# Moving the opening's modulation turns ahead of the ninth row tile in a one-core flow-matching step

### Which function is being tuned?

```python
mod = silu(c) @ w_ada + b_ada                    # one vector for the latent, one for the context tokens
shift1, scale1, gate1, shift2, scale2, gate2 = jnp.split(mod, 6, axis=-1)
h = rms_norm(x, norm_g[0]) * (1 + scale1) + shift1
z = h @ w_in                                     # then the mixers, w_out, and a SwiGLU network
```

### Which lines change?

The turns of blocks 0 and 1 move from behind units 10 and 11 to a place between the eighth and the ninth tile, and the two units that ran there run behind the ninth tile. Units 14 and 15 and the turn of block 2 move behind the first group of `first_unit`'s first half; the turn of block 3 moves from there to behind the second group. ScalarE copies the ninth tile out after its first pass over group 0, and the rows of blocks 2 and 3 after groups 0 and 1. VectorE's first modulation no longer waits for the tiles; each group waits for its own three. The first weight block is loaded four units sooner.

```diff
--- before.py
+++ after.py
@@ -108,7 +108,6 @@
 SQUARE_AT, OUT_AT = (59, 60, 61, 63), (60, 61, 62, 64)
 E2_TAIL = KT - 3
 ROW_BANK = (7, 4, 6)
-ADA_TURNS = (2 * ADA_G + 2, 2 * ADA_G + 3, 3 * ADA_G + 3)
 ADA_ORDER = (0, 2, 1, 3)
 START_LOADS = 2
 CHAIN = (1, 0, 2)
@@ -784,7 +783,7 @@
                 if count == 32:
                     sp.wait_ge(landed, 16)
                 sp.dma_start(place, w_ada[ADA_G * ada_block(n // ADA_G) + n % ADA_G]).then_inc(landed, 16)
-                if n == ADA_FIRST - 3:
+                if n == 2 * ADA_G + 1:
                     for half in range(2):
                         r = slice(512 * half, 512 * half + 512)
                         sp.dma_start(raw[:, 0, r], w_stream[0, :, r]).then_inc(s_raw[0], 16)
@@ -985,13 +984,6 @@
             def ada_first(n):
                 blk = n // ADA_G
                 ada_unit(n, n, n % ADA_G, blk % 2, blk - 1 if blk >= 2 else None)
-                if n in ADA_TURNS:
-                    done = ADA_TURNS.index(n)
-                    if done == 0:
-                        pe.wait_ge(s_padd, 2 * (LAT // P) - 1)
-                    elif done == 2:
-                        pe.wait_ge(s_modc, 1)
-                    ada_turn(done, done % 2)
 
             def start():
                 for c in range(3):
@@ -1001,7 +993,11 @@
                     x_tile(c)
                     if c + 3 < LAT // P:
                         spread_row(c + 3)
-                    for _ in range(2 if c >= 2 else 0):
+                    if c == NT - 2:
+                        pe.wait_ge(s_padd, 2 * (LAT // P) - 1)
+                        for blk in range(2):
+                            ada_turn(blk, blk)
+                    for _ in range(2 if 2 <= c < NT - 2 else 0):
                         if n == 0:
                             pe.wait_ge(s_cpad, 1)
                             pe.wait_ge(s_early, 32)
@@ -1009,7 +1005,7 @@
                             pe.wait_ge(s_padd, 2 * 5 + 1)
                         ada_first(n)
                         n += 1
-                for n in range(n, ADA_FIRST):
+                for n in range(n, ADA_FIRST - 2):
                     ada_first(n)
 
             def z_part(zi, zi0, shift, b, first=False):
@@ -1040,6 +1036,11 @@
                         if half:
                             m.then_inc(s_unit if b == NG - 1 else s_zmm, 3 if b == NG - 1 else 1)
                         elif b == 0:
+                            for n in range(ADA_FIRST - 2, ADA_FIRST):
+                                ada_first(n)
+                            pe.wait_ge(s_modc, 1)
+                            ada_turn(ADA_FIRST // ADA_G - 2, 0)
+                        elif b == 1:
                             ada_turn(ADA_FIRST // ADA_G - 1, 1)
 
             def z_unit(zi, zi0, first, i):
@@ -1524,12 +1525,9 @@
                         ada_out(0, ADA_G - 1)
                     elif c == 7:
                         ada_out(1, 2 * ADA_G - 1)
-                x_out(NT - 1)
-                ada_out(2, 3 * ADA_G - 1)
                 split(ADA_FIRST, ADA_FIRST)
                 act.wait_ge(s_padd, 2 * (LAT // P))
                 act.wait_ge(s_prow, LAT // P)
-                act.wait_ge(s_xn, 2 * NT)
                 for half in range(2):
                     if half:
                         act.wait_ge(s_mod, 1)
@@ -1538,15 +1536,18 @@
                     for g in range(NG):
                         r = slice(g * GW, (g + 1) * GW)
                         k = KH * half + 2
+                        act.wait_ge(s_xn, 2 * NT // NG * (g + 1))
                         for a, b, col in halves(g):
                             x = xn[:, k, g * GW + a:g * GW + b]
                             act.activation(x, x, ACT.Identity, bias=mod[:, k, col:col + 1],
                                            scale=A1[:, k, col:col + 1]).then_inc(s_cpad, 1)
+                        if half == 0 and g == 0:
+                            x_out(NT - 1)
                         for k in range(KH * half, KH * half + KH):
                             h_full_ready(act, g, k)
                             act.copy(h_hi[:, k, r], xn[:, k, r]).then_inc(s_hh, 1)
-                        if half == 0 and g == 0:
-                            ada_out(3, 4 * ADA_G - 1)
+                        if half == 0 and g < 2:
+                            ada_out(2 + g, (3 + g) * ADA_G - 1)
 
             def z_evac(zi, zi0, shift, b, scale=1.0, func=ACT.Copy, by_residue=False):
 
@@ -2661,7 +2662,6 @@
                     if c + 1 < LAT // P:
                         add_pos(c + 1)
                     x_norm(c)
-                dve.wait_ge(s_xn, 2 * NT)
                 modulation(0)
                 dve.wait_ge(s_modc, 2)
                 order = [(g, k) for half in range(2) for g in range(NG) for k in range(KH * half, KH * half + KH)]
@@ -2670,6 +2670,7 @@
                         modulation(1)
                         dve.wait_ge(s_mod, 1)
                     if i < len(order) and order[i][1] % KH == 0:
+                        dve.wait_ge(s_xn, 2 * NT // NG * (order[i][0] + 1))
                         h_full(dve, order[i][0], order[i][1], s_hf)
                     if i == 2:
                         split(ADA_FIRST, ADA_FIRST, 0)
@@ -2698,13 +2699,13 @@
             pieces = k_dft[F_UNITS + LAT // P]
             pool.dma_start(pos_row[:], pieces[0:6 * POS_ROWS].rearrange("(a q) n -> a (q n)", a=6)).then_inc(s_pos, 16)
             pool.dma_start(sel[:], pieces[6 * POS_ROWS, 0:6 * P].rearrange("(a p) -> a p", a=6)).then_inc(s_pos, 16)
-            pool.wait_ge(s_xn, 2 * NT)
             for half in range(2):
                 if half:
                     pool.wait_ge(s_mod, 1)
                 else:
                     pool.wait_ge(s_modc, 2)
                 for g in range(NG):
+                    pool.wait_ge(s_xn, 2 * NT // NG * (g + 1))
                     for k in range(KH * half + 1, KH * half + KH, 2):
                         h_full(pool, g, k, s_hfp)
             pool.wait_ge(s_hlo, KT * NG)
```

### What did one profiled run look like?

How to read it: one execution, slowest core, us unless ns; L and a number is a source line. 1 busy time by engine, 2 the same in 40 slices (tenths; PEclk the granted TensorE clock), 3 DMA queues, 4 the chain that set the end, 5 groups by cost and what they waited for, 6 DMA issues and landing times. The chain is left out here.

```text
span 1719.8 us, 24685 instructions
## 1 busy us (share of the span) xinstructions
PE 1684.3 (98%) x9558; PEld 1595.6 (93%) x9558; DVE 990.5 (58%) x1666; ACT 634.0 (37%) x1112; POOL 217.9 (13%) x331
## 2 busy tenths in 40 slices
PE   6999999999999999999999999999999999999996
PEld 3899999989999999998988899999999999888885
DVE  5744542344343444466978985555554443589885
ACT  7412113332322222234667582222222222354442
POOL 1300001322232232311000000000000001000000
PEclk9999999999999999999999999999999999999998
DMA  9655445754555556689976332222111226477683
GB/s 352 239 198 180 163 155 190 245 187 137 177 174 166 188 191 207 194 273 267 288 231 195 114 127 77 77 72 77 68 66 64 77 77 211 139 207 240 186 278 126
DMA packets 155579, 295.74 MB, mean 172 GB/s; under 512 B 12761, under 2 KB 91932, under 8 KB 155466
## 3 DMA queue, kind: packets, MB, share of 16 engines
q1 hardware_dynamic: 112896, 167.40, 30.2%
q0 software_dynamic: 26240, 86.59, 15.5%
q10 hardware_dynamic: 16336, 40.29, 6.5%
HBM read 226.46 MB, written 67.82 MB: 171 GB/s over the span
## 5 line engine op out<-in xcount | busy, mean ns | idle before, releaser
L675 PE MATMUL bank<-h_hi,w_hi 128*128 128x384 f32 x1080 | 370.2, 343 | 3.0 <-DVE h_lo L2680 1.6
L677 PE MATMUL bank<-h_hi,w_lo 128*128 128x384 f32 x1080 | 361.3, 335 | 0.0
L676 PE MATMUL bank<-h_lo,w_hi 128*128 128x384 f32 x1080 | 361.1, 334 | 0.0
L1994 DVE TENSOR_TENSOR w_lo<-raw,w_hi 128x1024 fp32r<-128x1024 f32 x154 | 187.4, 1221 | 140.1 <-ACT w_hi L1495 140.0
L675 PEld LDWEIGHTS bank<-h_hi,w_hi 128*128 128x128 f32 x1080 | 202.8, 188 | 7.6 <-DVE h_lo L2680 4.6
L676 PEld LDWEIGHTS bank<-h_lo,w_hi 128*128 128x128 f32 x1080 | 203.1, 188 | 0.1
L677 PEld LDWEIGHTS bank<-h_hi,w_lo 128*128 128x128 f32 x1080 | 202.7, 188 | 0.0
L1495 ACT CAST w_hi<-raw 128x1024 fp32r<-128x1024 f32 x154 | 159.4, 1053 | 101.7 <-DMA raw<-in_w_stream 46.6
L677 PE MATMUL bank<-w_hi,a_lo 128*128 128x512 f32 x352 | 136.9, 389 | 0.0
L676 PE MATMUL bank<-w_lo,a_hi 128*128 128x512 f32 x352 | 136.9, 389 | 0.0
L675 PE MATMUL bank<-w_hi,a_hi 128*128 128x512 f32 x352 | 136.9, 389 | 0.0
(11 more groups left out here) (358 smaller groups left out, 3367.8 us busy)
## 6 DMA issues: line engine op xcount, KB each, us to landing
raw<-in_w_stream SPq DMA_DIRECT2D x144, 512.0 KB, 4.6
z_scratch<-z_st ACTq DMA_DIRECT2D x44, 576.0 KB, 2.9
raw<-in_w_stream SPq DMA_DIRECT2D x90, 256.0 KB, 4.5
raw<-in_w_ada SPq DMA_DIRECT2D x35, 512.0 KB, 4.3
mg<-z_scratch ACTq DMA_DIRECT2D x24, 576.0 KB, 5.2
a_raw<-f_scratch SPq DMA_DIRECT2D x44, 256.0 KB, 3.8
a_raw<-f_scratch SPq DMA_DIRECT2D x22, 320.0 KB, 3.8
zt<-z_scratch POOLq DMA_DIRECT2D x27, 256.0 KB, 4.3
```

The source lines that it names most:

```text
L675: pe.matmul(out, a_hi, b_hi, start=start, stop=False)
L676: pe.matmul(out, a_hi, b_lo, start=False, stop=False)
L677: return pe.matmul(out, a_lo, b_hi, start=False, stop=stop)
L1994: dve.tensor_tensor(w_lo[:, slot], raw[:, slot], w_hi[:, slot].bitcast(F32), ALU.subtract).then_inc(s_wlo, 1)
```

### How long did it take before?

| | |
|---|---|
| time, median of 3 runs | 1723.79 us (1720.97 to 1724.57) |
| time of the profiled execution | 1721.56 us |
| its span | 1719.8 us |
| PE busy | 1684.3 us (98%) |
| DVE busy | 990.5 us (58%) |
| ACT busy | 634.0 us (37%) |
| POOL busy | 217.9 us (13%) |

### What happened to the run time?

The kernel needs nearly the same time, 0.23% more.

The changed kernel takes 1728.81 us (median of 20 runs, 1724.65 to 1732.39), the kernel before in the same rounds 1724.78 us (20 runs, 1720.97 to 1729.19). The ratio is 1.0023, with a 95% interval of 1.0016 to 1.0030: 4.0 us slower (2.8 to 5.2). The profiled execution of the changed kernel took 1725.06 us.

The account below looks back on a forecast made before the run. GpSimd's sixteen modulation passes were taken to bound the opening, up to TensorE's second weight block; 3.4 us gained at the front, all lost in a new wait, plus 1.5 us at the end, gave 1725.0 us, within 1721.0 to 1727.6.

Parts of the forecast that it names:

- GpSimd's sixteen passes: Opening, up to TensorE's second weight block at 60.09 us: modulation passes run back to back for 19.10 us and set its end.
- the first modulation at 34.2 us: VectorE, opening: without its 3.90 us wait for the ninth row tile, the first modulation comes 3.4 us earlier, at about 34.2.
- ScalarE would reach its casts no sooner: ScalarE, opening: its weight split waits for a modulation unit; the ninth tile's copy (1.07 us) now precedes the casts of h.
- a new wait for the last turn: VectorE reaches its second modulation at about 46.2 us as before, then waits for TensorE's last turn, made to 48.9.
- all the gain at the front would be lost there: Opening: the 3.4 us gained at the front is all lost in VectorE's new wait before the second modulation.
- nothing behind the opening changes: After TensorE's second weight block starts: the rest of the kernel stays as it was.
- GpSimd's first eight passes: GpSimd's first half of the modulation passes, opening: through at about 44.0 us instead of 47.7.
- the size of the loss: End of the opening: GpSimd's passes end at 58.8 us instead of 57.3, so TensorE's second block starts 1.5 us late.
- Second modulation, that of the second half of the channels, done at 49.2 us: VectorE, opening: TensorE finishes the second group at about 47.9 us, the last turn at 48.9; modulation done at about 49.2.
- Eight passes of 1.19 us, 9.5 in all: GpSimd behind the second modulation: eight passes of 1.19 us each, ending at 58.8 us instead of 57.3.

### Why was the prediction wrong: right mechanism, loss sized too small?

The forecast was 1725.0 us, 1.2 above the three-run median of 1723.79, in a range of 1721.0 to 1727.6. Measured were 1728.81 us against 1724.78, 4.0 us more (ratio 1.0023, 1.0016 to 1.0030). Of the 3.8 us between forecast and measurement, 1.0 is the base, which three runs had put too low, and 2.8 is the loss itself (4.0 instead of 1.2).

**The main cause** is that units 14 and 15 and the turns of blocks 2 and 3 were moved behind the first two groups of the first weight block. (A unit is a step of c times w_ada on TensorE, a turn brings the row that it makes back across the partitions, and a group is 384 tokens.) The modulation of the second half of the channels, which VectorE makes from those turns, then came at 49.83 us instead of 46.26. GpSimd's last eight passes, which scale and shift that half and may start only behind it, started at 50.30 instead of 47.39 and ended at 60.55 instead of 57.29; TensorE took up its second weight block, which ends the part that the change touches, at 63.36 instead of 60.09, 3.27 us late. With this move alone, and the first turns left at their old place, the kernel was as slow (ratio 1.0026, 1.0014 to 1.0037). With the other move alone it was not slower (0.9994, 0.9985 to 1.0003), and in the trace its second block came 1.5 us sooner, counted from the same units of the opening.

**What held.** The forecast named GpSimd's sixteen passes as what sets the end of the opening, put the first modulation at 34.2 us (33.74 measured), said that ScalarE would reach its casts no sooner (first cast 39.61 after, 39.55 before), that VectorE would come to a new wait for the last turn (4.39 us), and that all the gain at the front would be lost there. It also said that nothing behind the opening changes: 3.27 of the 3.4 us by which the span grew were there by the second weight block.

**What came out by luck.** GpSimd's first eight passes were to be through at about 44.0 us, and ended at 44.07. But the forecast had them run without a break at the old mean of 1.19 us, and its own 3.4 us off 47.7 would have given 44.3 (the old first half ended at 47.40, not 47.7). In the trace the first four took 2.78 us in all, and GpSimd then waited 2.81 us for ScalarE's copy of the ninth tile, a wait that the forecast did not name.

**The step that failed** is the size of the loss: the second weight block was to start 1.5 us late, and started 3.27 us late. Two terms were too small:

- *Second modulation, that of the second half of the channels, done at 49.2 us*, behind two units, two groups and two turns on TensorE. It was done at 50.21 (50.04 and 0.17). The forecast priced this work by rows at the upper clock, and missed what the moved units had done where they were: they kept TensorE busy until the first group. Without them the engine was idle for 2.64 us, and from 41.60 to 45.10 us the granted clock was 0.52, the lower level, where it had been 1.00 before. With three products that nothing reads put into that gap, the clock stayed at 1.00, and the second modulation and the second weight block both came 1.63 us sooner, measured from the same units of the opening; 0.33 us of it was there before the first group, so 1.30 is the clock's, more than the 1.0 by which this term was short. That kernel was 0.09% slower than before (0 to 0.18%) instead of 0.23%. The Trainium skill, page "TensorE: Matmul & The Clock Gate", section "What's actually happening", has it that the clock is throttled by default and that activity releases it; the trace agrees, with 0.00 us of work from 38.30 to 40.90 ahead of the 0.52.
- *Eight passes of 1.19 us, 9.5 in all.* They took 10.25 us. The forecast used the mean of all sixteen passes of the old trace, and the old second half alone had taken 9.90. The other 0.35 us came with passes that start right behind the second modulation: they took 10.25 us as well with the first turns moved alone, where VectorE was not held up, so its wait is not the cause, and what else is stays open. That VectorE's work beside the passes bears on their length is shown: when VectorE did four of its subtractions during its wait instead, the eight passes took 8.83 us, and the second weight block came at 61.92 us instead of 63.36.

The two together make 1.0 + 0.7 us, and with the forecast's 1.5 that is 3.2 of the trace's 3.27.

**What stays open.** The measured 4.0 us (2.8 to 5.2) holds the trace's 3.3; whether the rest is more than noise wasn't settled. The clock fell a second time, to 0.50 from 52.40 to 55.40 us, after TensorE had done nothing from 49.80 to 50.80. This was not taken away by itself; it too is missing in the run with the three products in the gap.

### What carries over to other kernels?

Work that is moved off a critical start has two prices to look up: when its result is next needed, and what its engine does in the place that it leaves. Here the result came 3.6 us later, to a chain that had had 0.8 us to spare for it (done at 46.62 us, needed at 47.39), and the place it left was an idle gap of 2.64 us, behind which TensorE's granted clock fell to half for 3.5 us. In this kernel the gain at the head of a two-part job was lost because the second part's input did not come sooner too, but later.

### What did the runs show of the hardware?

A GpSimd pass over 128x384 f32 took twice as long beside a busy VectorE. Here are the passes of that shape (busy us, mean ns of one | idle before). The first two rows are of the changed kernel, from 34 to 38 us and from 50 to 61 us:

```profile
L659 POOL TENSOR_SCALAR xn<-xn,A,mod 128x384 f32<-128x384 f32 x4 | 2.8, 702 | 31.8 <-DVE A L2018 31.8
...
L659 POOL TENSOR_SCALAR xn<-xn,A,mod 128x384 f32<-128x384 f32 x4 | 5.8, 1454 | 6.2 <-DVE A L2018 6.2
```

The next two are of the kernel in which VectorE does four of its subtractions before the second modulation, and so has less to do just behind it: the first two passes there (50.30 to 51.75 us), then the next two (51.80 to 54.60 us).

```profile
L659 POOL TENSOR_SCALAR xn<-xn,A,mod 128x384 f32<-128x384 f32 x2 | 1.5, 762 | 6.2 <-DVE A L2018 6.2
...
L659 POOL TENSOR_SCALAR xn<-xn,A,mod 128x384 f32<-128x384 f32 x2 | 2.9, 1434 | 0.0
```

The engines in those four stretches, in the same order (columns: start and end, length, busy time of PE, PEld, DVE, ACT, POOL, then clock, DMA share, GB/s):

```profile
34.00:37.10 3.10, 2.88 (x20) 0.90 (x18) 0.59 (x2) 0.00 (x0) 2.78 (x4) 1.00 1.03 412
50.30:56.05 5.75, 4.95 (x19) 4.60 (x20) 5.75 (x11) 4.31 (x9) 5.75 (x4) 0.70 1.01 406
...
50.30:51.75 1.45, 1.45 (x10) 1.34 (x8) 0.79 (x2) 1.45 (x4) 1.45 (x2) 1.00 0.94 359
51.80:54.60 2.80, 2.23 (x11) 1.75 (x11) 2.80 (x6) 2.62 (x6) 2.80 (x2) 1.00 1.02 413
```

A pass took 702 ns with VectorE busy for 19% of the stretch (0.59 of 3.10), 762 with 54% (0.79 of 1.45), and 1434 and 1454 with VectorE busy throughout. Nothing else in the rows goes with it: the fast passes stand beside an idle ScalarE and beside a fully busy one (1.45 of 1.45), the DMA traffic was 412 GB/s at 702 ns and 413 at 1434, and TensorE's clock was 1.00 at 762 and at 1434. In the kernel before, the four passes of this shape in the second half took 1454 ns too, so these four got no slower by the change. The Trainium skill, page "GPSIMD Engine Reference", section "Key points", says that GpSimd shares its SBUF interfaces with VectorE, in contention with VectorE's instructions that have two SBUF inputs or run in a two-port mode; the low parts of h are subtractions of two SBUF tiles, and the trace agrees. A pass was not timed beside each of VectorE's operations alone.
